# Index scores of a sparse attention in units of 512 keys, with later projection steps between them

### Which function is being tuned?

```python
def one(i):
    ...
    rel = jax.nn.relu(jnp.einsum('bqjd,bkd->bqjk', qi_blk, k_idx).astype(F32))
    score = jnp.einsum('bqjk,bqj->bqk', rel, wi_blk)
    score = jnp.where((k_pos[None, :] <= q_pos[:, None])[None], score, -jnp.inf)
    _, sel = lax.top_k(score, n_sel)
```

### What was edited?

The scores of a slot are cut into units of at most 512 keys. A unit takes one pair of banks for both heads, and successive units alternate between two of them and between the two halves of the ReLU buffer; one ReLU instruction covers both heads. 44 steps of the later projections stand between the slots (before 32), and the rounds in which ScalarE takes finished groups or counts tile 7 are listed anew. VectorE does the end of a row in two parts: the count right behind the row, the flip behind the first pair of the next row. The row of 1024 ones that the scan reads is now a broadcast of one column. The mask of tile 2 is made ahead of the attention, and the others one tile earlier.

```diff
@@ constants
-        LATER_STEPS = [1 if t >= 4 else 2 for t, _ in SLOTS]
-        WIDEST_SLOTS = [slot for slot in range(4, len(SLOTS)) if slot not in (18, 22)]
-        WIDEST_ROUNDS = [0, 1, 2, 4] + list(range(7, 25, 2))
-        LATER_ROUNDS = [n for n in range(3, 31) if n not in WIDEST_ROUNDS]
+        UNITS = [(t, pair, c0, min(c0 + HALF, (t + 1) * P)) for t, pair in SLOTS for c0 in range(0, (t + 1) * P, HALF)]
+        LATER_STEPS = [1 if t == T - 1 else 2 for t, _ in SLOTS]
+        WIDEST_SLOTS = [slot for slot in range(5, len(SLOTS)) if slot != 22]
+        LATER_ROUNDS = [2, 3, 5, 7, 9, 12, 14, 16, 18, 20, 22] + list(range(24, 31))
+        WIDEST_ROUNDS = [n for n in range(24) if n not in LATER_ROUNDS]
-        ones_row = g(10688, SEQ)
@@ TensorE
-                def index_pair(slot):
-                    t, pair = SLOTS[slot]
-                    n = lg.next()
-                    lg.next()
-                    free = n if t >= 4 or SLOTS[slot - 1][0] >= 4 else n - 2
-                    if slot >= 1:
-                        pe.wait_ge(lg_taken, free)
-                    at = (slot % 2) * HALF if t < 4 else 0
-                    for c0 in range(0, (t + 1) * P, HALF):
-                        c1 = min(c0 + HALF, (t + 1) * P)
-                        for i in range(2):
-                            m = pe.matmul(PS[i][:, at + c0:at + c1], qTi[i * 64:i * 64 + 64, pair, t * P:(t + 1) * P],
-                                          kTi[i * 64:i * 64 + 64, c0:c1], start=True, stop=True)
-                    m.then_inc(lg_ready, 2)
+                def index_unit(u):
+                    t, pair, c0, c1 = UNITS[u]
+                    n = lg.next()
+                    if n >= 2:
+                        pe.wait_ge(lg_taken, n - 1)
+                    for i in range(2):
+                        m = pe.matmul(PS[n % 2][:, i * HALF:i * HALF + c1 - c0],
+                                      qTi[i * 64:i * 64 + 64, pair, t * P:(t + 1) * P],
+                                      kTi[i * 64:i * 64 + 64, c0:c1], start=True, stop=True)
+                    m.then_inc(lg_ready, 1)
@@ TensorE: after the last unit of a slot, LATER_STEPS[slot] project steps
-                for slot in range(len(SLOTS)):
-                    index_pair(slot)
+                for u, (t, pair, _, c1) in enumerate(UNITS):
+                    index_unit(u)
+                    if c1 == (t + 1) * P:
+                        for _ in range(LATER_STEPS[SLOTS.index((t, pair))]):
...
@@ ScalarE
-                def relu_pair(slot):
-                    t, _ = SLOTS[slot]
-                    w, at = (t + 1) * P, (slot % 2) * HALF if t < 4 else 0
-                    for i in range(2):
-                        n = lg.next()
-                        act.wait_ge(lg_ready, n + 1)
-                        if slot >= 1:
-                            act.wait_ge(rel_taken, n - 1)
-                        act.activation(rel[:, i, 0:w], PS[i][:, at:at + w], ACT.Relu).then_inc(rel_ready, 1)
-                        act.wait_ge(rel_ready, n + 1)
-                        act.sem_inc(lg_taken, 1)
+                def relu_unit(u):
+                    _, _, c0, c1 = UNITS[u]
+                    n = lg.next()
+                    at, w = (n % 2) * HALF, c1 - c0
+                    act.wait_ge(lg_ready, n + 1)
+                    if n >= 2:
+                        act.wait_ge(rel_taken, n - 1)
+                    act.activation(rel[:, :, at:at + w], PS[n % 2][:, :].rearrange("p (i c) -> p i c", i=2)[:, :, 0:w],
+                                   ACT.Relu).then_inc(rel_ready, 1)
+                    act.wait_ge(rel_ready, n + 1)
+                    act.sem_inc(lg_taken, 1)
@@ ScalarE, in the rounds
-                    if n == 0 or n in LATER_ROUNDS:
+                    if n in LATER_ROUNDS:
                         put_later(i)
@@ VectorE
-                    if j == 0:
-                        ins = dve.tensor_scalar(s, rel[:, i % 2, 0:w], wI[:, t, j:j + 1], None, ALU.mult)
-                    else:
-                        ins = dve.scalar_tensor_tensor(s, rel[:, i % 2, 0:w], wI[:, t, j:j + 1], s, ALU.mult, ALU.add)
+                def score(u):
+                    t, pair, c0, c1 = UNITS[u]
+                    n = lg.next()
+                    at, w = (n % 2) * HALF, c1 - c0
+                    s = scores[:, S_OFF[t] + c0:S_OFF[t] + c1]
+                    dve.wait_ge(rel_ready, n + 1)
+                    for i in range(2):
+                        j = 2 * pair + i
...
+                            ins = dve.scalar_tensor_tensor(s, rel[:, i, at:at + w], wI[:, t, j:j + 1], s, ALU.mult, ALU.add)
...
-                        if t in WIDE:
-                            wide_start(t)
-                        elif t == 4:
-                            search_start(range(4, 5))
-                        elif t == 2:
-                            search_start(range(2, 4))
+                    if pair == IDX_HEADS // 2 - 1 and c1 == (t + 1) * P:
+                        finish_row(t)
+                        search_count(t)
+                    if pair == 0 and UNITS[u - 1][0] == t + 1:
+                        search_flip(t + 1)
+                search_flip(2)
@@ VectorE, behind the search
-                chain(dve.memset(ones_row, 1.0))
...
-                        chain(dve.tensor_tensor_scan(b, ones_row[:, 0:w], s, 0.0, ALU.mult, ALU.add))
+                        chain(dve.tensor_tensor_scan(b, ones[:, 0:1].to_broadcast([P, w]), s, 0.0, ALU.mult, ALU.add))
...
-                    if t < T - 2:
-                        pick(t + 2, h)
+                    if t < T - 3:
+                        pick(t + 3, h)
...
+                for part in range(4):
+                    pick(2, part)
                 attend("dsa", extra=pick_and_norm)
```

More of the change, by code:

```diff
@@ L554, in _ @@
                 sp.dma_start(HT[0:HD, :, :], fox_qk_dram.rearrange("(h d) s -> d h s", d=HD)).then_inc(fox_in, 16)
-                sp.wait_ge(lg_taken, (T - 2) * IDX_HEADS)
+                sp.wait_ge(lg_taken, len(UNITS))
                 sp.dma_start(rowE[:, :, :], mla_dram.rearrange("(t p) n -> p t n", p=P)).then_inc(mla_w, 16)
@@ L685, in _ @@
                     if b == 12:
-                        pool.wait_ge(lg_taken, (T - 2) * IDX_HEADS)
+                        pool.wait_ge(lg_taken, len(UNITS))
                         chain(pool.memset(kTd_odd[0:HD, :], 0.0))
@@ L1057, in _ @@
                 step = 0
-                for slot in range(len(SLOTS)):
-                    index_pair(slot)
-                    for _ in range(LATER_STEPS[slot]):
-                        project_step(step // K, step % K)
-                        step += 1
+                for u, (t, pair, _, c1) in enumerate(UNITS):
+                    index_unit(u)
+                    if c1 == (t + 1) * P:
+                        for _ in range(LATER_STEPS[SLOTS.index((t, pair))]):
+                            project_step(step // K, step % K)
+                            step += 1
                 for step in range(step, K * len(later)):
@@ L1466, in _ @@
                 i = 0
-                for slot in range(len(SLOTS)):
-                    relu_pair(slot)
+                for u, (t, pair, _, c1) in enumerate(UNITS):
+                    relu_unit(u)
+                    if c1 < (t + 1) * P:
+                        continue
+                    slot = SLOTS.index((t, pair))
                     done = sum(LATER_STEPS[:slot])
@@ L1869, in _, with finish_row @@
                 rel = ATT_DSA[0]
[L1871 to L1876, removed]
-                    if j == 0:
-                        ins = dve.tensor_scalar(s, rel[:, i % 2, 0:w], wI[:, t, j:j + 1], None, ALU.mult)
-                    else:
-                        ins = dve.scalar_tensor_tensor(s, rel[:, i % 2, 0:w], wI[:, t, j:j + 1], s, ALU.mult, ALU.add)
[L1881 to L1885, removed]
+                def score(u):
[6 more added lines that the diff above has]
+                        j = 2 * pair + i
+                        if j == 0:
+                            ins = dve.tensor_scalar(s, rel[:, i, at:at + w], wI[:, t, j:j + 1], None, ALU.mult)
+                        else:
+                            if i == 0:
+                                dve.wait_ge(rel_taken, n)
+                            ins = dve.scalar_tensor_tensor(s, rel[:, i, at:at + w], wI[:, t, j:j + 1], s, ALU.mult, ALU.add)
+                        if i == 0:
+                            chain(ins)
+                        else:
+                            ins.then_inc(rel_taken, 1)
+                def finish_row(t):
+                    dve.wait_ge(rel_taken, lg.n)
+                    d = scores[:, S_OFF[t] + t * P:S_OFF[t] + (t + 1) * P]
+                    chain(dve.tensor_tensor(d, d, causal[:, :], ALU.add))
                 def row_of(t):
@@ L1900, in counts, with search_count @@
                     dve.wait_ge(vec_chain, chain.n)
```

(29 more changed lines are left out.)

### Where does the old version spend its time?

The page is one execution under the profiler, slowest core; times in us unless marked ns, Lnnn a source line. Parts: engine busy times, 40 slices in busy tenths (PEclk is TensorE's granted clock), DMA queues, the critical chain, the costliest instruction groups (busy, mean ns, idle before and its releaser), DMA issues.

```text
span 2774.7 us, 30141 instructions
## 1 busy us (share of the span) xinstructions
PE 2470.2 (89%) x10358; PEld 1398.0 (50%) x10374; DVE 1196.3 (43%) x2732; ACT 912.7 (33%) x1882; POOL 187.7 (7%) x370
## 2 busy tenths in 40 slices
PE   6999789789999689999689996997899995999994
PEld 3565334556654444444345642455566553444442
DVE  3434478865531421111333426789555224111115
ACT  2131379554531111111122215784545111111113
POOL 0000031000000010000200001310000000000002
PEclk9999999999999789999889999999999996999996
DMA  6100001301000569999511001013010015899975
GB/s 235 43 31 25 31 13 55 115 2 46 1 11 31 219 228 358 367 370 365 197 54 48 10 25 34 22 56 103 1 46 1 10 46 227 318 359 370 368 294 204
DMA packets 105712, 370.54 MB, mean 134 GB/s; under 512 B 20758, under 2 KB 40172, under 8 KB 81004
## 3 DMA queue, kind: packets, MB, share of 16 engines
q1 hardware_dynamic: 91760, 318.54, 32.0%
q0 software_dynamic: 13824, 50.34, 4.8%
HBM read 304.42 MB, written 64.30 MB: 133 GB/s over the span
## 4 chain that ended last, share of the span: by engine, by line
PE 70%; DVE 14%; issue 7%; ACT 6%; DMA 1%; PEldq 1%; PEld 1%; POOL 0%; DVEq 0%; ACTq 0%; SPq 0%; POOLq 0%
PE bank L1163 16%; PE bank L755 10%; PE bank L1180 8%; PE bank L1111 8%; PE bank L835 5%; PE bank L744 5%; PE bank L758 5%; PE bank L867 4%; ACT group_arena L1438 2%; ACT heads_cols L1430 2%; PE bank L1038 1%; PE bank L1124 1%; DVE softmax_stats L1733 1%; PE bank L1149 1%; DVE residual L2222 1%
## 5 line engine op out<-in xcount | busy, mean ns | idle before, releaser
L755 PE MATMUL bank<-w_ring,normed_cols 128*128 128x260 f32 (+4 forms) x1280 | 432.8, 490 | 5.0 <-ACT heads_cols L1463 3.2
L755 PEld LDWEIGHTS bank<-w_ring,normed_cols 128*128 128x128 f32 x1280 | 237.0, 191 | 172.7 <-issue 154.1
L758 PE MATMUL bank<-normed_cols,w_ring 128*128 128x512 f32 x640 | 284.4, 604 | 7.4 <-ACT group_arena L1340 6.5
L744 PE MATMUL bank<-ident,group_arena 128*128 128x128 f32 (+1 forms) x1200 | 187.3, 299 | 112.0 <-DVE group_arena L1661 86.4
L1180 PE MATMUL bank<-heads_cols,group_arena 128*128 128x512 f32 x512 | 231.8, 595 | 2.8 <-DVE group_arena L2182 2.8
L1163 PE MATMUL bank<-w_ring,group_arena 128*128 128x512 f32 x512 | 231.1, 605 | 3.3 <-issue 1.7
L744 PEld LDWEIGHTS bank<-ident,group_arena 128*128 128x128 f32 (+1 forms) x1200 | 144.3, 151 | 165.9 <-issue 90.0
L1163 PE MATMUL bank<-normed_cols,group_arena 128*128 128x512 f32 x512 | 224.9, 592 | 0.0
L1111 PE MATMUL bank<-w_ring,heads_cols 128*128 128x512 f32 x512 | 222.6, 594 | 2.0 <-DVEq L252 2.0
L758 PEld LDWEIGHTS bank<-normed_cols,w_ring 128*128 128x128 f32 x640 | 122.8, 194 | 161.5 <-issue 152.9
L2182 DVE COPY group_arena<-bank 128x256 f32<-128x256 f32 x64 | 27.1, 424 | 395.4 <-PE bank L1170 395.4
(11 more groups left out here) (322 smaller groups left out, 3063.3 us busy)
## 6 DMA issues: line engine op xcount, KB each, us to landing
heads_cols<-in_expert_w_down SPq DMA_DIRECT2D x64, 1024.0 KB, 9.0
w_ring<-in_expert_w_gate SPq DMA_DIRECT2D x32, 1024.0 KB, 10.0
w_ring<-in_expert_w_up SPq DMA_DIRECT2D x32, 1024.0 KB, 14.6
normed_cols<-in_expert_w_gate SPq DMA_DIRECT2D x32, 1024.0 KB, 10.3
normed_cols<-in_expert_w_up SPq DMA_DIRECT2D x32, 1024.0 KB, 15.0
expert_rows<-group_arena SPq DMA_DIRECT2D x64, 512.0 KB, 9.2
w_ring<-in_w_in SPq DMA_DIRECT2D x6, 2048.0 KB, 9.1
expert_rows<-heads_cols SPq DMA_DIRECT2D x1, 8192.0 KB, 27.7
```

Of the source, the lines that this page charges most:

```text
L744: last = pe.transpose(bank(4 + r % 2)[0:rows, col:col + src.shape[0]], src, ident[0:src.shape[0], 0:src.shape[0]])
L755: m = pe.matmul(out[:, 0:width], HT[:, k, part * P:(part + 1) * P], w, start=(k == 0), stop=(k == K - 1))
L758: m = pe.matmul(out[0:width, :], w, HT[:, k, part * HALF:(part + 1) * HALF], start=(k == 0), stop=(k == K - 1))
```

### How fast was the old version?

| | before |
|---|---|
| median of 3 runs | 2775.8 us |
| lowest, highest | 2769.75, 2779.78 us |
| profiled execution, its time | 2776.44 us |
| profiled execution, its span | 2774.7 us |
| TensorE matmul busy | 2470.2 us (89%) |
| VectorE busy | 1196.3 us (43%) |
| ScalarE busy | 912.7 us (33%) |
| GpSimd busy | 187.7 us (7%) |

### What happened to the run time?

Run time stayed within half a per cent, down by 0.42%.

| | before | changed |
|---|---|---|
| median | 2775.78 us (10 runs) | 2765.21 us (10 runs) |
| lowest, highest | 2769.37, 2780.62 us | 2757.47, 2769.65 us |
| profiled execution, time / span | 2776.44 / 2774.7 us | 2765.23 / 2763.5 us |

The ratio is 0.9958 with a 95% interval of 0.9947 to 0.9969: the kernel is faster by 10.6 us, 0.4%, where 24 us were forecast; the time lies just above the range.

What follows compares the result with a forecast made beforehand. It took the index stage as bound by a ScalarE-to-TensorE handover, with no engine full. Savings of 2 x (11 + 0.9) = 24 us took 2776 to 2752 us, range 2741 to 2765 in 8 cases of 10.

Steps and rivals of the forecast that it cites:

- What bounds the old index stage, and that units free it: Index stage: no engine full, TensorE waits 1.47 us a slot for the second ReLU; 512-key units let engines overlap.
- The load of each engine after the change: Index stage: VectorE 61.3 + 8 = 69 us, ScalarE keeps 60 plus some 8 for completions, TensorE 76, less at full clock.
- A stage of 86 us: Index stage: three engines at 69 to 76 us, in strict order and coupled by two buffers, will take 86 us.
- Eleven microseconds saved in each of two layers: Index stage: falls from 97 to 86 us, saving 11 us in each layer.
- The search keeps its time: The 31 search rounds keep 13 wide trials and their pitch, bounded by ScalarE and VectorE: nothing given back.
- The row of ones: Replacing the row of ones that the scan reads saves 0.91 us a layer.
- The masks ahead: DSA attention: the first mask ahead only moves VectorE work within a stretch that VectorE bounds, no change.
- The rival named in the forecast: Split scores and coupled buffers eat the overlap; 4 us of mask delays attention: 2784 us. Slower by over 0.3%: chance 0.02.

### Why was the prediction wrong in its size?

The forecast was 2752 us from 2776; 2765.2 was measured. The main cause of the gain is in the index stage, where matmul, ReLU and score of different units now overlap in tile 7: the stage fell from 97.4 and 92.8 us in the two layers to 87.9 in both, 14.4 us together, of which 10.0 lie between the first score of tile 7 and the first of tile 6. The main cause of the miss is the new order of the masks (tile 2's ahead of the attention, the others a tile earlier), which the forecast had at no cost: it lengthened the DSA attention by 10.9 us in the two layers. With the masks put back, all else as changed, the kernel took 2757.9 us, 0.9938 of the time before, against 0.9958. The second cause is that the index stage saved 14.4 us where 22 were forecast.

- **What bounds the old index stage, and that units free it: right for tile 7, and not for the whole stage.** The forecast said that no engine is full and that TensorE waits for the second ReLU before each slot. It does so in tiles 7 to 4, and tile 7 went from 20.2 to 15.2 us, its scores now standing without gaps on VectorE. In tiles 3 and 2 TensorE was already full, 9.15 of 9.15 us in tile 3 of the second layer, and stayed so. In the second layer the stage outside tile 7 took 72.6 us before and 72.7 after, with 1.7 us of tile 7's row end moved into it. The end of a row was cut in two in the same change, and no run has that cut alone, so its share of the gain is not known.
- **The load of each engine after the change: near.** VectorE was put at 69 us and measured 69.5, ScalarE at 60 busy and measured 59.9. TensorE was put at 76, less at full clock, and measured 78.2 at full clock (79.4 at 0.98 in the second layer). A score of 512 keys has a pitch of 0.82 us, against the 0.78 taken from the old trace.
- **A stage of 86 us: within 2, by judgement more than by working.** It is 87.9. The 86 was chosen above the busiest engine's 76 and not added up. In tiles 6 to 4 TensorE's load is not the limit: with twelve steps fewer between their slots it has 71.3 us of work in the stage in place of 78, and the stage is 87.0 us. In tiles 3 and 2 TensorE is full. What holds tiles 6 to 4 stays open; the order of ReLUs, trial counts and row ends on ScalarE and VectorE is a guess that was not tested.
- **Eleven microseconds saved in each of two layers: wrong, a term mis-sized.** It came out 9.5 and 4.9 us. The 97 us were those of the first layer alone, where half clock was granted for 17.1 us (matmuls of 3.36 us where their like take 1.77); the second layer's stage, with 3.4 us of half clock, took 92.8 us. With the old index code and 10.2 us of half clock it took 95.2 us, in the second layer of the kernel with the masks ahead alone. So doubling the first layer overstated the 22 us by 4.5, and the stage of 87.9 in place of 86 accounts for the other 3 us. The 4.4 us that the first layer saved outside tile 7 are about this difference in clock; whether the half clock left it because of the units was not tested.
- **The search keeps its time: right.** 103.2 us before, 103.0 after. The twelve extra steps brought nothing: with 32 steps the kernel took 2757.3 us and with 44 it took 2757.9, both with the masks back.
- **The row of ones: right.** With the masks back, the first maximum of the attention comes 4.92 us behind the search in place of 6.05. The scan that read the row takes 0.96 us for 384 elements with the row and with the broadcast. The Trainium skill, in "DVE: opcode table, instruction layouts, handler registers and perf-mode slots", section "6. Datapath and trigger behaviour", says that the scan's program runs at half throughput because it routes a result backward; the two equal times fit a pace set by that and not by the form of the operand.
- **The masks ahead: "only moves VectorE work within a stretch that VectorE bounds: no change": the step that failed.** With the masks in their old places the mask of tile 2 stands between the two maxima of tile 0, where VectorE otherwise waits for ScalarE and TensorE. Put ahead, it runs while both others stand idle, and the first maximum comes 3.9 us later. With only that mask ahead and tile 0 left without one, VectorE waits 2.84 us for TensorE behind tile 0's maxima. With mask 3 in that place and all others following, as in the changed kernel, the delay grows to 7.4 us by the twelfth maximum. The last mask is then done 7 us sooner, but tile 5 has none beside it: VectorE falls to 4.95 us busy in 10 with TensorE full, and only 2.0 of the 7.4 us are won back. A stretch can be bounded by VectorE only as long as VectorE has work to put in it. Either way the attention ends 5.4 to 5.9 us later in each layer. On the kernel before, the new order of the masks alone made it 9.0 us slower (2783.5 us, ratio 1.0032, interval 1.0021 to 1.0043). Of the loss with only the first mask ahead, 2.9 us are the wait and the exposed mask, and the other 3 fall in a stretch where TensorE ran at half clock; whether that stretch follows from the edit was not tried.
- **The rival named in the forecast** had its mask part right, some 4 us of mask work that delays the first attention unit undiminished: the first maximum came 3.9 us later. Its part on the units, that splitting the scores eats the whole overlap, was wrong for tile 7 and close to true for the rest of the second layer's stage.

The remaining 5.5 us of the faster span are in stretches whose code is the same, and the forecast had no term for them; without them the miss would have been larger.

### What carries over to other kernels?

Work on an engine that seems to bound a stretch is not free to move within it: ask what each engine does beside it at the old and at the new place, and what the engine will wait for where the work was. When a saving is read from one layer and doubled, read the second layer too, with its granted clock. Splitting a handover of whole buffers between three engines paid here although it gave VectorE an eighth more work (61.8 to 69.5 us), but only in the tile where the engines had room: look at a stage tile by tile, as its mean (no engine full) hid tiles in which TensorE was full.

### What did the runs show of the hardware?

The clock that TensorE is granted moves time between stages whose code is the same. The MLA and FoX attention of the second layer, from its first to its last maximum, took 144.6 us before and 141.6 after. The windows show TensorE full, or nearly so, in both, but in the kernel before at 0.88 of the clock:

```profile
2020.00:2055.00 35.00, 34.54 (x243) 23.13 (x243) 18.15 (x46) 17.49 (x52) 0.00 (x0) 0.88 0.26 91
```

and at full clock in the changed kernel, with 283 matmul instructions in place of 243 (the stage begins 6.7 us sooner there, so the two windows do not hold quite the same part of it):

```profile
2020.00:2055.00 35.00, 35.00 (x283) 23.86 (x282) 19.60 (x47) 18.96 (x48) 0.00 (x0) 1.00 0.10 32
```

In the kernel with the masks put back it was the first layer that had 141.6 us and the second 144.6. Over the six traces, with the same 1148 matmul instructions each time, this attention took 141.6 us in the five cases at a granted clock of 1.00, 143.5 to 143.7 us in three at 0.98 and 144.5 to 144.6 us in four at 0.97. A change of 3 us in one trace's stage can thus be the clock, at 10.2 us of half speed here.

Ahead of the DSA attention of the changed kernel TensorE ended the projections at 495.8 us and stood idle for 5.2 us; half clock was granted from 498.4 us on. From the end of the search to the first maximum TensorE is busy for 2.82 us only, and the granted clock is 0.50, 1.2 GHz:

```profile
500.72:509.54 8.82, 2.82 (x12) 2.26 (x12) 8.15 (x21) 1.47 (x2) 0.00 (x0) 0.50 0.87 287
```

The Trainium skill, in "TensorE: Matmul & The Clock Gate", section "Part 1: The HAM clock gate (the "warmup" mystery)", calls half clock the default state, which activity lifts; this window agrees. At that place it cost nothing that can be seen: VectorE is busy for 9.52 of the 10 us that follow, at a clock of 0.58, and for 9.59 at 0.93 with the masks back.
